# One-tile batches in the expert stage of a hybrid decoder block on eight cores

### What is the reference?

```python
# per token: 8 heads x 16 experts; hf is the normalised token, u_tab and v_tab are 16384 x 1024
cand = (s1[..., :, None] + s2[..., None, :]).reshape(t, PEER_HEADS, TOPK * TOPK)
best, pos = lax.top_k(cand, TOPK)
experts = (e1 * N_KEYS + e2).reshape(t, PEER_HEADS * TOPK)
gates = softmax(best)
u = u_tab[experts]
a = gelu(einsum('td,tkd->tk', hf, u)) * gates
out = einsum('tk,tkd->td', a, v_tab[experts])
```

### Which lines change?

Every tile is a batch. There are now 64 batches in place of 33, so the batch numbers at which the scoring, the ranking and the taking of indices happen are doubled, and the steps between the parts of a ranking too. The order on TensorE becomes BC 0, BC 1, BC 2, V 0, BC 3, V 1, and so on, to BC 62, V 60, BC 63, V 61, V 62, V 63. Before it ended with BC 62, BC 63, V 60, V 61, V 62, V 63.

```diff
-BATCHES = [range(g, g + 2) for g in range(0, TILES - 2, 2)] + [range(TILES - 2, TILES - 1), range(TILES - 1, TILES)]
+BATCHES = [range(g, g + 1) for g in range(TILES)]

-SCORE_AT = 6
-RANK_AT = {1: 0, 2: 5, 3: 12}
-TAKE_AT = {1: 4, 2: 9, 3: 16}
-ROWS_AT = [list(batch) for batch in BATCHES] + [[]]
-ROWS_AT[-3] += ROWS_AT[-2]
-ROWS_AT[-2] = []
+SCORE_AT = 12
+RANK_AT = {1: 0, 2: 10, 3: 24}
+TAKE_AT = {1: 8, 2: 18, 3: 32}
+ROWS_AT = [[0, 1]] + [[g] for g in range(2, TILES)] + [[], []]

@@ ScalarE
-                if RANK_AT[s] == k - 1:
+                if RANK_AT[s] == k - 2:
                     exp(s)
@@ VectorE
-                    elif RANK_AT[s] == k - 1:
+                    elif RANK_AT[s] == k - 2:
                         rank_second(s)
-                    elif RANK_AT[s] == k - 2:
+                    elif RANK_AT[s] == k - 4:
                         for sub in range(SUBS):
                             pick(s, sub)
-                    elif RANK_AT[s] == k - 3:
+                    elif RANK_AT[s] == k - 6:
                         gates(s)
```

### What did one profiled run look like?

How to read it: one execution, slowest core, us unless ns; L and a number is a source line. 1 busy time by engine, 2 the same in 40 slices (tenths; PEclk the granted TensorE clock), 3 DMA queues, 4 the chain that set the end, 5 groups by cost and what they waited for, 6 DMA issues and landing times.

```text
span 340.7 us, 4630 instructions; the slowest of 8 cores (334.7 to 340.7 us)
## 1 busy us (share of the span) xinstructions
PE 278.4 (82%) x1614; PEld 133.3 (39%) x1614; DVE 183.7 (54%) x718; ACT 55.4 (16%) x111; POOL 74.5 (22%) x96
## 2 busy tenths in 40 slices
PE   6999999999999874986997699778767767665674
PEld 5998443887355552421333133213211211211211
DVE  1333899942221481289784976796543443443461
ACT  3042122124411231211003100120000000000003
POOL 1000054000200054022341225224224224224100
PEclk9999999999998867566788688667577778789777
DMA  7999999999999969999999999999999999999980
GB/s 164 310 337 320 334 332 347 325 348 334 337 338 333 340 220 274 309 360 284 332 319 334 338 316 334 323 335 329 333 338 338 339 331 329 340 341 336 326 271 32
DMA packets 15922, 106.95 MB, mean 314 GB/s; under 512 B 1782, under 2 KB 2422, under 8 KB 3484
## 3 DMA queue, kind: packets, MB, share of 16 engines
q0 software_dynamic: 9504, 67.11, 59.7%
q1 hardware_dynamic: 6252, 39.42, 35.2%
q10 hardware_dynamic: 144, 0.13, 0.1%
HBM read 106.40 MB, written 0.26 MB: 313 GB/s over the span
## 4 chain that ended last, share of the span: by engine, by line
PE 47%; DMA 31%; DVE 14%; issue 2%; ACT 2%; another core or an unknown queue 2%; SPq 1%; POOL 0%; DVEq 0%; ACTq 0%
DMA rows<-table,idx 27%; PE psum L641 10%; PE psum L412 9%; DVE rows L1151 7%; DMA wslot<-weights 5%; PE psum L506 4%; PE psum L480 4%; PE psum L632 4%; PE psum L427 3%; PE psum L400 3%; DVE picked L1089 2%; PE psum L614 1%; PE psum L533 1%; PE psum L495 1%
## 5 line engine op out<-in xcount | busy, mean ns | idle before, releaser
L1151 DVE SCALAR_TENSOR_TENSOR rows<-rows,psum 128x1024 f32<-128x1024 f32 x64 | 78.1, 1220 | 60.1 <-DMA rows<-table,idx 47.8
L632 PE MATMUL psum<-hsplit,sel 64*128 64x512 f32 x256 | 55.7, 527 | 45.5 <-DVEq L846 44.2
L818 POOL DMA_INDIRECT rows<-table,idx x62 | 58.3, 940 | 156.2 <-PE psum L641 121.1
L641 PE MATMUL psum<-rows,wide_w 128*32 128x512 f32 x512 | 86.0, 806 | 0.0
L632 PEld LDWEIGHTS psum<-hsplit,sel 64*128 64x128 f32 x256 | 24.5, 232 | 95.4 <-DVEq L846 78.6
L641 PEld LDWEIGHTS psum<-rows,wide_w 128*32 128x32 f32 x512 | 16.2, 131 | 44.5 <-issue 36.1
L765 ACT ACTIVATE ge<-dots 128x2 f32<-128x2 f32 (+1 forms) x33 | 6.7, 203 | 157.5 <-DVE rows L1151 153.4
L916 DVE SCALAR_TENSOR_TENSOR cacc<-cpad,prm,cacc 128x64 f32<-128x64 f32 x120 | 30.2, 327 | 0.1
L400 PE MATMUL psum<-xT,wslot 128*128 128x96 f32 (+1 forms) x160 | 18.7, 276 | 0.1
L400 PEld LDWEIGHTS psum<-xT,wslot 128*128 128x128 f32 x160 | 18.2, 192 | 1.4 <-issue 1.2
L412 PE MATMUL psum<-wslot,hnT 128*64 128x256 f32 x128 | 18.5, 450 | 0.1
(11 more groups left out here) (177 smaller groups left out, 233.7 us busy)
## 6 DMA issues: line engine op xcount, KB each, us to landing
wslot<-weights SPq DMA_DIRECT2D x34, 1024.0 KB, 23.1
xr<-xw SPq DMA_DIRECT2D x4, 512.0 KB, 16.0
keyT<-keys SPq DMA_DIRECT2D x1, 1024.0 KB, 14.6
rows<-table,idx POOLq DMA_INDIRECT x62, 17.2
cst<-consts SPq DMA_DIRECT2D x1, 173.0 KB, 12.1
thin_rope<-rope SPq DMA_DIRECT2D x1, 144.0 KB, 15.4
out<-x SPq DMA_DIRECT2D x1, 128.0 KB, 1.8
out<-x ACTq DMA_DIRECT2D x1, 128.0 KB, 2.1
```

The source lines that it names most:

```text
L632: mm = pe.matmul(psum[:, BANK["BC", g][half], :], sel[tok, g % NT, :], hsplit[tok, part, :], start=(part == 0), stop=(part == 1))
L641: mm = pe.matmul(psum[q * 32:(q + 1) * 32, ACC, :], wide_w[:, g % Z_SLOTS, th, NT - 1 - n:NT - 1 - n + T // 2], rows[:, slot, 1, half * HD ...
L818: pool.indirect_dma_start(rows[:, g % G_SLOTS, :, :].rearrange("p a d -> p (a d)"), None, table, bass.IndirectOffsetOnAxis(idx[:, g // SNT ...
L1151: dve.scalar_tensor_tensor(u, u, 1.0, psum[:, b:b + 2, :].rearrange("p b d -> p (b d)"), ALU.mult, ALU.mult, accum_out=dots[:, g:g + 1]).t ...
```

### How long did it take before?

| what | value |
|---|---|
| time, median of 3 runs | 339.7 us (339.03 to 340.77) |
| the profiled execution: its time, its span | 342.5 us, 340.7 us (core 4) |
| spans of the eight cores | 334.7 to 340.7 us |
| TensorE matmul busy | 278.4 us (82%) |
| VectorE busy | 183.7 us (54%) |
| ScalarE busy, GpSimd busy | 55.4 us (16%), 74.5 us (22%) |
| bytes moved by DMA | 106.95 MB, mean 314 GB/s |
| of these by the gathers | 67.11 MB |
| gather, median from issue to landing | 17.2 us |
| VectorE's dot products, idle in front of them for a gather | 47.8 us |
| gathers issued | 62 whole ones from 122.3 to 308.0 us, then four half ones |

### Faster or slower?

Slower: a run takes 1.7% more time than it did.

The change made the kernel slower: 346.06 us (median of 4, 345.29 to 347.85) against 339.73 us, a ratio of 1.017 with an interval of 1.010 to 1.024. The profiled execution took 345.99 us, with a span of 344.2 us on core 3 (the eight cores: 331.8 to 344.2 us).

What follows compares the result with a forecast made beforehand. The prediction took the DMA engines to bound the kernel where the change acts. With nothing expected in the steady part and 1.8 us saved in the tail, it forecast 337.9 us from 339.73, range 335.8 to 340.2 us.

Steps and rivals of the forecast that it cites:

- The gather stage is bound by DMA, so freeing slots earlier brings nothing: Gather stage, DMA engines 99% to 100% busy: gathers issued earlier only queue longer; no gain expected in the steady part.
- Where the ranking falls VectorE is crowded, but full slots should cover that: Ranking stretch: VectorE is busy for 8.50 of 10 us, but full slots should cover that; no loss expected.
- The batch numbers are doubled, so the work stands where it was: Ranking and scoring positions: an unstated assumption that doubled batch numbers leave the work in place; no size given.
- The strongest other way: Ranking stretch: gelu waits hold VectorE, slots come late, gather queue runs dry, about 342 us; slower by over 0.5%: chance 0.12.
- The end is 1.8 us shorter, as V 60 leaves the last block on TensorE: Tail: V 60 moves into idle time at about 326 us, saving 1.8 us, taken between 1.55 and 2.6.

### Why was the prediction wrong?

The main cause of the measured 6.3 us: the change doubled the batch numbers at which VectorE ranks experts, and so put every ranking piece one tile too early, between the two tiles of a former pair. With the ranking pieces one batch later, and with them only ScalarE's exponential that belongs to them, the kernel took 342.58 us beside 342.23 us for the kernel before on the same chip, a ratio of 0.999 (0.996 to 1.002), where the change as it was had 1.017 in a set of runs of its own. The ranking of each later quarter of the tiles was moved together; the gap read in the traces lies at that of the third quarter, and how the others share in the loss was not tested.

Point by point:

- **The gather stage is bound by DMA, so freeing slots earlier brings nothing.** Right for the steady part. The DMA engines were 99% busy from 250 to 300 us before and after. With the ranking in its place, one-tile batches gave the time of before.
- **Where the ranking falls VectorE is crowded, but full slots should cover that.** This step failed. I had read 8.50 of 10 us busy on VectorE and a DMA share of 1.00, and took the second as slack; it says that the queue was not empty, not how much was in it. In the changed kernel the gather into the slot of tile 13 went out 6.9 us after that into the slot of tile 12, and on the slowest core the DMA engines were 0.60 busy from 190 to 200 us and 0.80 from 200 to 210, a lack of 6.0 us. Over the eight kernels measured, the lack of DMA from 150 to 230 us on the worst core and the loss of time stand in the same order: 1.2 us and -0.6, 1.4 (the kernel before), 2.5 and +0.4, 2.8 and +0.4, 3.4 and +2.6, 6.4 and +5.1, 8.1 and +6.3, 13.2 and +11.2. The two are not one thing, though: the core with 8.1 us ended at 338.9 us, ahead of the slowest at 344.2.
- **The batch numbers are doubled, so the work stands where it was.** The prediction did not say it, but its sum rested on it: it looked at how much was added to VectorE and not at what stands between which tiles. A piece at batch k stood behind tile 2k + 1 and came to stand behind 2k. One such piece (3.6 us, rank_second) held dot product 13, and another (rank_first) held dot product 11, so V 11, and so the fourth scoring behind it on TensorE, which started 1.4 us after dot product 12 where it had been 0.2.
- **The strongest other way: waits for each gelu hold VectorE back, slots come free late, the gather queue runs dry, 342 us.** The chain from late slots to a dry queue was right, and to be slower by over 0.5% got a chance of only 0.12; its cause and size were not right. The many short waits of about half a microsecond are harmless: all of them are in the kernel that took 342.58 us. What hurt was one long wait, 8.55 us, when ScalarE's copies of the fourth scoring stood in front of the gelu of tile 12 with dot product 13 still undone, and the ranking piece behind it. Splitting just the batch of tiles 12 and 13 in the kernel before, with the copies in front of the gelu of tile 12 and the ranking piece behind its weighing, cost 5.1 us. With the copies alone moved behind the gelu of tile 13, the changed kernel was 2.6 us slower than the kernel before, not 6.3. With the ranking pieces in their old place and the copies left in front, they cost nothing that shows.
- **The end is 1.8 us shorter, as V 60 leaves the last block on TensorE.** Wrong as a term of the sum. From the start of the last dot product to the end, the slowest core of before (core 4) needed 10.2 us and the slowest of after (core 3) 7.7, but core 4 itself came down only to 9.3, and the mean over the eight cores was 8.7 and 8.8 us. On other cores a late V waited for its half gather already, and that wait stayed. The 10.2 us belonged to one core at its low clock (0.50 granted from 330 to 332 us).

The last V products on core 2 show that. Before:

```profile
327.85 1.07 PE L641 MATMUL psum<-rows,wide_w 128*32 128x512 f32 x8 [1.10 <-DMA rows<-table,last_idx]
...
329.08 1.07 PE L641 MATMUL psum<-rows,wide_w 128*32 128x512 f32 x8 [0.17 <-DMA rows<-table,last_idx]
```

After:

```profile
331.04 1.07 PE L639 MATMUL psum<-rows,wide_w 128*32 128x512 f32 x8 [1.72 <-DMA rows<-table,last_idx]
...
332.33 1.73 PE L639 MATMUL psum<-rows,wide_w 128*32 128x512 f32 x8 [0.22 <-DMA rows<-table,last_idx]
```

In the changed kernel VectorE kept to its own order: the broadcast for dot product 13 was ready at 181.10 us, and the dot product ran at 194.23, behind a weighing and a ranking piece that it did not need. The Trainium skill, in "PSUM — Partial Sum Buffer", section "Engine vs sequencer instructions", says that the queues of ScalarE, VectorE and GpSimd are strictly first in, first out; the trace agrees.

What stays open is why some cores were spared. In the changed kernel the four cores that began their dot products last (from 140.6 us on) needed 199.8 us in the mean from there to the end; the four late ones of the kernel before needed 196.2. The other four needed 199.8 too, but had needed 200.4 before. So the loss falls on the late cores. Two cores had no gap at all and ended at 331.8 and 333.7 us; their first dot products came at 132.9 and 134.5 us, where the mean of the eight was 138.9. In the kernel before with one batch split it was the same: a lack of 4.3 to 6.4 us on the four cores that began from 143.4 us on, and of 0.8 us at most on the four that began by 140.9. An early start would leave more gathers in the queue; no run tested that.

### What carries over to other kernels?

When a batch size changes, positions counted in batches have to be mapped to what stands in front of and behind them on each in-order engine, not multiplied: batch k of two ends at tile 2k + 1. A DMA share of 1.00 does not say how many transfers are queued; look at when the slots come free against the time one transfer takes. And a saving at the end read on the slowest core should be looked up on the others before it enters the sum.

### What did the runs show of the hardware?

TensorE was granted a higher clock for the same work in shorter pieces. In the steady stretch from 250 to 300 us the slowest core of the changed kernel had a granted clock of 1.00 (2.4 GHz throughout) with 28.48 us busy, where the slowest of before had 0.79 (part of the time at 1.2 GHz) with 34.45 us. Over the eight cores it was 0.86 to 1.00, but 0.77 on core 1, where it had been 0.76 to 0.83. It goes with the order on TensorE and not with the batches: one-tile batches with two broadcasts and two V in turn had 0.81 to 0.86 in that stretch, and the two other kernels with that order 0.77 to 0.90. The three other kernels with one broadcast and one V in turn had 0.90 to 1.00 on 23 of their 24 cores. A recorded V matmul took 674 ns in the mean on the slowest core, and 806 before. None of it brought time: with the ranking in its place the kernel had that clock and the time of before, in a stretch where the DMA engines are 99% busy.

From 230 to 300 us the cores of the changed kernel moved 337 to 341 GB/s, against 330 to 336 before, at the same share of 0.99 to 1.00. No run settled why. The Trainium skill, in "Perfetto Trace Analysis", section "Roofline", gives 358 GB/s as a core's share of memory bandwidth when both cores of a pair draw on it; every 70 us mean here lies below that, so the trace agrees.
